# Reordered opening of the first layer: x loads behind the weights, norms between table steps and evictions, adaLN blocks spread over later stages

**Trace summary.** How to read it: one execution, slowest core, us unless ns; L and a number is a source line. 1 busy time by engine, 2 the same in 40 slices (tenths; PEclk the granted TensorE clock), 3 DMA queues, 4 the chain that set the end, 5 groups by cost and what they waited for, 6 DMA issues and landing times.

```text
span 2214.8 us, 38296 instructions; the slowest of 8 cores (2197.8 to 2214.8 us)
## 1 busy us (share of the span) xinstructions
PE 1957.2 (88%) x13512; PEld 1070.4 (48%) x13512; DVE 1267.7 (57%) x2907; ACT 919.3 (42%) x1847; POOL 156.1 (7%) x203
## 2 busy tenths in 40 slices
PE   1367979997999988999998997999799999999997
PEld 0134435553554545555554553555355555555553
DVE  5773788882456357664345288888245623434356
ACT  3762653444437343442117464445443732121203
POOL 1002001000100001110000100100000000000000
PEclk9979989998999989999999998999899999999999
DMA  9877211211742247655446422210263222222214
GB/s 191 192 136 108 51 21 26 39 24 72 138 112 39 41 83 133 122 104 87 76 97 159 106 50 40 39 33 17 73 137 112 39 39 39 39 39 39 39 20 154
DMA packets 156444, 171.87 MB, mean 78 GB/s; under 512 B 7712, under 2 KB 151200, under 8 KB 156128
## 3 DMA queue, kind: packets, MB, share of 16 engines
q0 software_dynamic: 91728, 99.40, 28.0%
q1 hardware_dynamic: 31088, 50.71, 7.1%
q10 hardware_dynamic: 33440, 19.31, 3.3%
HBM read 225.32 MB, written 32.96 MB: 117 GB/s over the span
## 4 chain that ended last, share of the span: by engine, by line
PE 68%; DVE 17%; DMA 7%; issue 4%; ACT 3%; ACTq 1%; DVEq 0%; POOL 0%; POOLq 0%
PE ps L354 52%; DVE sb_arena L1209 12%; PE ps L355 7%; DMA sb_wts<-w_ada 3%; PE ps L573 3%; PE ps L580 2%; DMA sb_wts<-w_in 2%; PE ps L472 1%; DVE sb_arena L797 1%; PE ps L376 1%; DVE sb_aux L1209 1%; PE ps L505 1%; PE ps L365 1%; DVE sb_x L1252 1%; DVE sb_bA L797 1%
## 5 line engine op out<-in xcount | busy, mean ns | idle before, releaser
L354 PE MATMUL ps<-sb_hb,sb_wts 128*128 128x416 bf16 (+2 forms) x4480 | 916.3, 345 | 83.2 <-DMA sb_wts<-w_in 29.5
L354 PEld LDWEIGHTS ps<-sb_hb,sb_wts 128*128 128x128 bf16 x4480 | 434.8, 100 | 443.9 <-issue 120.7
L1252 DVE SCALAR_TENSOR_TENSOR sb_x<-ps,sb_mod,sb_x 128x416 f32<-128x416 f32 (+1 forms) x400 | 247.7, 641 | 171.8 <-PE ps L355 171.3
L354 PE MATMUL ps<-sb_bA,sb_wts 128*128 128x416 bf16 (+1 forms) x1680 | 334.0, 339 | 7.2 <-DVE sb_x L1252 5.9
L354 PE MATMUL ps<-sb_bB,sb_wts 128*128 128x416 bf16 (+1 forms) x1680 | 335.0, 340 | 6.0 <-DVE sb_bB L1209 6.0
L1002 ACT ACTIVATE sb_tb<-ps 128x416 bf16<-128x416 f32 (+1 forms) x320 | 156.5, 515 | 345.4 <-PE ps L355 323.5
L354 PEld LDWEIGHTS ps<-sb_bB,sb_wts 128*128 128x128 bf16 x1680 | 164.9, 98 | 136.7 <-issue 9.7
L354 PEld LDWEIGHTS ps<-sb_bA,sb_wts 128*128 128x128 bf16 x1680 | 164.4, 98 | 136.9 <-issue 9.7
L355 PE MATMUL ps<-sb_hb,sb_wts 128*128 128x416 bf16 (+3 forms) x640 | 220.0, 344 | 0.0
L1209 DVE TENSOR_TENSOR sb_arena<-sb_arena,sb_s5c 128x512 f32<-128x512 f32 (+1 forms) x276 | 169.4, 646 | 14.3
L967 ACT ACTIVATE sb_hb<-sb_x 128x416 bf16<-128x416 f32 (+1 forms) x200 | 91.4, 532 | 166.7 <-DVE sb_x L1252 127.7
(11 more groups left out here) (146 smaller groups left out, 1735.6 us busy)
## 6 DMA issues: line engine op xcount, KB each, us to landing
sb_wts<-w_ff POOLq DMA_DIRECT2D x64, 512.0 KB, 7.4
sb_wts<-w_ada POOLq DMA_DIRECT2D x48, 512.0 KB, 8.2
sb_wts<-w_in POOLq DMA_DIRECT2D x40, 512.0 KB, 7.6
sb_x<-xT SPq DMA_DIRECT2D x8, 1664.0 KB, 20.6
sb_wts<-tctab POOLq DMA_DIRECT2D x16, 640.0 KB, 4.2
xs<-sb_x SPq DMA_DIRECT2D x4, 1664.0 KB, 6.2
sb_x<-xs SPq DMA_DIRECT2D x4, 1664.0 KB, 16.4
yT<-sb_x SPq DMA_DIRECT2D x4, 1664.0 KB, 6.1
```

The costliest lines, as they stand in the source:

```text
L354: h.matmul(bank[:, 0:tn], lhsT=wts[:, s, k, 128 * mm:128 * mm + 128], rhs=bufk(src, k, t0, tn), start=(k == 0), stop=False)
L1252: done(h.scalar_tensor_tensor(out=x[:, m, 0:hc], in0=p[:, 0:hc], scalar=mod[:, gate + m, 0:1], in1=x[:, m, 0:hc], op0=ALU.mult, op1=ALU.ad ...
```

**Timings so far.**

| | before |
|---|---|
| time, median of 3 runs | 2233.97 us (2224.3 to 2462.05) |
| profiled execution, its own time | 2216.4 us |
| its span on the slowest core (core 2) | 2214.8 us |
| spans of all cores | 2197.8 to 2214.8 us |
| PE busy | 1957.2 us (88%) |
| DVE busy | 1267.7 us (57%) |
| ACT busy | 919.3 us (42%) |
| PE's share in the 40 slices, first eight | 1 3 6 7 9 9 7 9 tenths |
| DVE's share in the same slices | 5 7 7 3 7 8 8 8 tenths |

**Task.**

```python
for l in range(DEPTH):                                   # DEPTH = 2, D = 1024
    mod = silu(c) @ w_ada[l] + b_ada[l]                  # 6*D columns
    sh1, sc1, gt1, sh2, sc2, gt2 = split(mod, 6)
    h = rmsnorm(x, g_norm1[l]) * (1.0 + sc1) + sh1
    pu, pv, ps, pga, pgb = split(h @ w_in[l], 5)         # U, V, S, GA, GB
    y_a = gelu(pu) * causal_chunk_mix(rmsnorm(gelu(pv), g_v[l]), w_spatial[l], b_spatial[l])
    y_b, h_last = s5_branch(ps, ...)                     # diagonal complex scan, then GELU and a GLU
    merged = sigmoid(pga) * y_a + sigmoid(pgb) * y_b
    x = x + gt1 * (merged @ w_out[l])
    h = rmsnorm(x, g_norm2[l]) * (1.0 + sc2) + sh2
    x = x + gt2 * (square(relu(h @ w_ff1[l])) @ w_ff2[l])
y = rmsnorm(x, g_final)
```

**Change tried.** The adaLN blocks 4 to 11 of the first layer leave the S stage: they follow V, U, GA and GB, one behind each half, the last two behind the first half of GB, and they take their turn in the three slots like all other blocks. The S tiles begin when the first half of the S weights is there. The tiles x 1 to x 3 are loaded one after another, behind the S weight halves; the second S half and the first V block wait for x loads. On PE the statistics of the next tile come after two output blocks instead of four, from tile 2 on. On DVE and ScalarE the table steps, norms and evictions of the opening are put in another order, and the eviction of S tile 0 is cut in two.

```diff
@@ order of the weight blocks @@
-        ada = [] if l == 0 else [10, 11]
+        ada = list(range(4, 12)) if l == 0 else [10, 11]
         seq += [("S", l, 0), ("S", l, 1)]
-        if l == 0:
-            seq += [("ada", 0, b) for b in range(4, 12)]
...
-def weight_slots():
-
-    out, n = [], 0
-    for name, l, b in SEQ:
-        if name == "ada" and l == 0 and b >= 4:
-            out.append(0)
-        else:
-            out.append(n % NWS)
-            n += 1
-    return out
...
@@ -414,16 +397,16 @@
             stat(N, 0)
             for b in range(4):
                 ada(0, b)
-            slots = [weights(("S", 0, 0)), weights(("S", 0, 1))]
+            slots = [weights(("S", 0, 0))]
             for ti in UP:
-                s_tile(0, slots, ti, 0, 4)
+
+                m0 = 4 if ti < 2 else 2
+                s_tile(0, slots, ti, 0, m0)
                 if ti + 1 < 5:
                     stat(N, ti + 1)
-                if ti:
-                    ada(0, 3 + 2 * ti)
-                s_tile(0, slots, ti, 4, 8)
-                if ti < 4:
-                    ada(0, 4 + 2 * ti)
+                if ti == 0:
+                    slots.append(weights(("S", 0, 1)))
+                s_tile(0, slots, ti, m0, 8)
 
         def fd3_norm_and_s(l):
             slots = [weights(("fd3", l, 0)), weights(("fd3", l, 1))]
@@ -1151,16 +1134,29 @@
         e.wait_ge(const_ld, const_ld.at("all"))
         for_states, for_features = first_act_s(e, h), first_act_c(e, h)
         advance(for_states, 3)
-        advance(for_features, 6)
+        advance(for_features, 1)
         norm_b(N, UP, 0)
         advance(for_features, 2)
         norm_squares(N, UP, 1)
-        for j in range(1, 5):
-            norm_root(N, UP, j)
-            norm_b(N, UP, j)
-            if j < 4:
-                norm_squares(N, UP, j + 1)
-                advance(for_states, (0, 2, 3, 2)[j])
+        advance(for_features, 1)
+        norm_root(N, UP, 1)
+        norm_b(N, UP, 1)
+        advance(for_features, 2)
+        norm_squares(N, UP, 2)
+        advance(for_features, 1)
+        norm_root(N, UP, 2)
+        advance(for_features, 1)
+        norm_b(N, UP, 2)
+        norm_squares(N, UP, 3)
+        advance(for_states, 2)
+        norm_root(N, UP, 3)
+        norm_b(N, UP, 3)
+        norm_squares(N, UP, 4)
+        advance(for_states, 1)
+        norm_root(N, UP, 4)
+        advance(for_states, 1)
+        norm_b(N, UP, 4)
+        advance(for_states, 3)
         for l in range(DEPTH):
             states(l)
             v_stage(l)
@@ -1266,14 +1262,12 @@
             if ti == 4:
                 resid_samples(name, l, 0, 8)
 
-        def s_evac(ti):
+        def s_evac(ti, m0=0, m1=8):
             t0, tn = TT[ti]
-            if ti == 0:
-                own(("gw", 0, 1, 7))
             if ti == 3:
                 own(("wc", 0, 1, 8))
                 e.wait_ge(act_done, act_done.at(("wc", 0, 1, 8)))
-            for m in range(8):
+            for m in range(m0, m1):
                 e.wait_ge(mm_done, mm_done.at(("S", 0, m, ti)))
                 done(h.tensor_copy(out=bufk(bA, m, t0, tn), in_=pst_of["S", 0, m, ti][:, 0:tn]), ("S", 0, m, ti))
 
@@ -1495,25 +1489,32 @@
         N = ("n1", 0)
         advance(gen_dve(e, h, 0, [("a", 0)]), 1)
         for_states, for_features = gen_dve(e, h, 0, [("s", 1)]), gen_dve(e, h, 0, [("c", 1)])
-        advance(for_states, 3)
-        advance(for_features, 6)
+        advance(for_states, 4)
+        advance(for_features, 2)
         e.wait_ge(const_ld, const_ld.at("all"))
         for b in range(4):
             modulation(0, b)
         norm(N, UP, 0)
+        advance(for_states, 1)
         advance(for_features, 2)
-        for ti in range(1, 5):
-            norm(N, UP, ti)
-            advance(for_states, (0, 1, 1, 2, 0)[ti])
-            s_evac(ti - 1)
-            if ti > 1:
-                modulation(0, 1 + 2 * ti)
-            modulation(0, 2 + 2 * ti)
-            advance(for_states, (0, 1, 2, 0, 0)[ti])
+        s_evac(0, 0, 4)
+        advance(for_features, 1)
+        norm(N, UP, 1)
+        advance(for_features, 1)
+        s_evac(0, 4, 8)
+        advance(for_features, 2)
+        norm(N, UP, 2)
+        s_evac(1)
+        advance(for_states, 1)
+        norm(N, UP, 3)
+        s_evac(2)
+        advance(for_states, 2)
+        norm(N, UP, 4)
+        advance(for_states, 2)
+        s_evac(3)
         s_evac(4)
-        modulation(0, 11)
         for l in range(DEPTH):
-            later = [] if l == 0 else [10, 11]
+            later = list(range(4, 12)) if l == 0 else [10, 11]
 
             def mod_due():
                 if later:
@@ -1576,11 +1577,14 @@
 
         def load(n):
             key = SEQ[n]
-            s = SLOT[n]
-            if s in SLOT[:n]:
-                before = max(j for j in range(n) if SLOT[j] == s)
-                e.wait_ge(mm_done, mm_done.at(freed(SEQ[before])))
+            s = n % NWS
+            if n >= NWS:
+                e.wait_ge(mm_done, mm_done.at(freed(SEQ[n - NWS])))
             name, l, b = key
+            if key == ("S", 0, 1):
+                e.wait_ge(x_ld[1], x_ld[1].at("first"))
+            if key == ("V", 0, 0):
+                e.wait_ge(x_ld[3], x_ld[3].at("first"))
             if name == "tc":
                 for i in range(2):
                     e.wait_ge(tab_st[i], tab_st[i].at(("tc", l)))
@@ -1646,11 +1650,11 @@
             src = ac_d[0:1, 8 * g:8 * g + 8, :, :].rearrange("o k i n -> o (k i n)")
             h.dma_start(out=arena[16 * g:16 * g + 16, :], in_=src.to_broadcast([16, 2048])).then_inc(car_ld.sem, car_ld.dma(0))
 
-        e.wait_ge(w_ld[2], w_ld[2].at(("ada", 0, 2)))
+        e.wait_ge(w_ld[1], w_ld[1].at(("S", 0, 0)))
         h.dma_start(out=xt(1), in_=cols(xT3, 1)).then_inc(x_ld[1].sem, x_ld[1].dma("first"))
-        e.wait_ge(w_ld[0], w_ld[0].at(("ada", 0, 3)))
+        e.wait_ge(w_ld[2], w_ld[2].at(("S", 0, 1)))
         h.dma_start(out=xt(2), in_=cols(xT3, 2)).then_inc(x_ld[2].sem, x_ld[2].dma("first"))
-        e.wait_ge(w_ld[1], w_ld[1].at(("S", 0, 0)))
+        e.wait_ge(x_ld[2], x_ld[2].at("first"))
         h.dma_start(out=xt(3), in_=cols(xT3, 3)).then_inc(x_ld[3].sem, x_ld[3].dma("first"))
         for i in range(2):
             e.wait_ge(tab_st[i], tab_st[i].at("x"))
```

More of the change, by code:

```diff
@@ L116 @@
 SEQ = weight_sequence()
-def weight_slots():
-    out, n = [], 0
-    for name, l, b in SEQ:
-        if name == "ada" and l == 0 and b >= 4:
-            out.append(0)
-        else:
-            out.append(n % NWS)
-            n += 1
-    return out
-SLOT = weight_slots()
 def build_nc():
@@ L348, in weights @@
             used[0] += 1
-            e.wait_ge(w_ld[SLOT[n]], w_ld[SLOT[n]].at(key))
-            return SLOT[n]
+            e.wait_ge(w_ld[n % NWS], w_ld[n % NWS].at(key))
+            return n % NWS
         def project(bank, s, mm, src, t0, tn, key):
```

**Effect.** The kernel now needs 1.6% less time.

The changed kernel takes 2193.54 us (median of 4 runs, 2192.28 to 2194.62). Beside the kernel before the ratio is 0.984, 95% interval 0.9803 to 0.9878; before stands there on two executions only, 2224.3 and 2233.97 us. A second comparison in a later session, with five executions of before, gave 2196.13 us and 0.9888 (0.9869 to 0.9908). So the change gains between 1 and 2%: 36 us of 2229 by the first comparison, 25 us of 2222 by the second. Medians, means and ratios leave out executions in which one die of the chip ran at a lower clock.

What follows compares the result with a forecast made beforehand. The prediction took the opening as bound by loads until the S tiles start, then by DVE work and small adaLN loads; -50 us there and +5 for moved blocks gave -45, so 2188 us, range 2168 to 2216.

Steps and rivals of the forecast that it cites:

- The first S matmul at 62 to 65 us instead of 86: First layer's opening: starting on the first S weight half alone moves the first S matmul from 86.30 to 62 to 65 us.
- DVE paces the rest up to the states: First layer's opening: from the first S matmul on, DVE work sets the pace until the states start.
- 84 us of DVE work and 10 of waits behind the first S matmul: Opening: of 124.8 us DVE work, less about 2.5 for modulations, 84 remain at 62 us, plus some 10 of waits.
- states at 155 to 165: End of the opening: the states start at 155 to 165 us instead of 210.47, a gain of about 50 us.
- The work term: Opening, behind the first S matmul: 84 us of DVE work remain before the states.
- the term for the waits: Opening, behind the first S matmul: some 10 us of waits for the later, chained x loads and the last tile.
- The moved adaLN blocks cost 5 us: Later first-layer stages: eight blocks of 1.0 us move in; charge 5 us, 2.5 for modulations inside the scan, 2.5 for the rest.
- the wait for the V scales: TensorE's 14.2 us wait, set by DVE, forecast to help swallow most of the moved adaLN blocks' cost.
- this gap, with 8 us of load: Second GB half: two adaLN blocks stand ahead, its weight load starts only when the first half has ended, about 8 us.
- slow case: Opening and scan: late x loads hold every norm, missing GB weights delay the scan; no opening gain, 2245 us; slower: chance 0.03.
- -50 + 5 = -45 us: Whole kernel: about 50 us gained in the opening, 5 us charged for the moved adaLN blocks, leading to 2188 us.
- Faster by over 2%: Whole kernel: outcome given chance 0.49, against 0.48 for within 2% and 0.03 for slower.

**Why the prediction was too large in its gain.**

**Main cause.** The kernel became faster because its opening became shorter: the states of the first layer start at 170.5 us instead of 208.4 (median of the cores), and of these 37.9 us 26 are left at the end of the traces, 28 to 30 in the mean of all executions. The new order of table steps, norms and evictions has the largest part, 17 to 18 us at the end: with it put back alone on DVE and ScalarE the states start at 182.4 us and the kernel takes 0.9945 of before. With the adaLN blocks moved alone the states start 19.7 us earlier, yet the kernel stays at 0.9992 of before, as the blocks cost in their new places most of what they no longer cost in the old. The new loads have the smallest part: with the loads put back alone the states start at 174.8, and the kernel takes 0.9898. What order and loads would bring without the moved blocks was not measured.

**The first S matmul at 62 to 65 us instead of 86: right.** It runs at 62.10. These 24 us alone would have gained little: with the loads put back it runs at 71.80 and the states start only 4 us later; with the order on DVE and ScalarE put back it runs at 79.04, waiting for the norm.

**DVE paces the rest up to the states: right. 84 us of DVE work and 10 of waits behind the first S matmul, states at 155 to 165: too early, this step failed first.** They start at 171.2 on the slowest core. DVE was busy 87.3 us from the first S matmul on, and idle for 21.8 of 109.1. The work term was nearly met, with 5 us in it of another kind; the term for the waits was the worse one: 10 us forecast, 21.8 measured. Two things were missed:

- 5 us of DVE time that the sum didn't hold; without them the 87.3 us would be about 82. The load of the sample states is issued when DVE has finished the last norm, which the new order sets ahead of the last table steps; so GpSimd's four products on these states run at 142.8 to 150.5 us, beside those steps. Two groups of DVE products take 4.53 and 3.43 us in place of 1.29 each, and the last S tile waits for them. With that load held back the states start at 163.6 (168.6 with the whole change in the same session). With the order on DVE and ScalarE put back the load is issued at 168.79 us, behind the last table step, and the groups take 1.29 us each. In the kernel before, GpSimd did this work from 204.95 us on, where DVE had only short casts to do. The Trainium skill, page "SBUF — State Buffer", section "SBUF: two separate sides", calls the port pair that DVE and GpSimd share an exclusive lock, taken also by a DVE instruction with two SBUF inputs when the GpSimd instruction reads SBUF, so that one of the two waits for the whole instruction of the other. The trace agrees: the products that lengthened read two SBUF operands, each ends 0.54 or 0.55 us after a GpSimd product ends, and in the run with the load held back DVE's casts from PSUM beside the same GpSimd products take their usual 0.57 us.
- The tail. Tile 3 can't be evicted before the last table step, whose scratch lies in the same columns, and tile 4 can't start before tile 3 leaves the banks. So 15.2 us of TensorE work (156.0 to 171.2) stand behind DVE's last table step, and DVE is busy for 7.5 us of them. The prediction put one sum of 10 us for all of DVE's waits, where this tail alone holds 7.7 us idle. The other 14.1 us lie ahead of it, in short waits of at most 3.0 us, most of them for ScalarE.

**The moved adaLN blocks cost 5 us: too little, 12 in the traces (8 to 10 by the mean over all executions), the second miss next to the opening.** The first two blocks were indeed swallowed by the wait for the V scales: from the start of V to the end of the first U half before takes 111.0 us (231.9 to 342.9) and after 110.8 (193.1 to 303.9). The next four were not; from there to the end of the first GB half before takes 119.7 us (to 462.6) and after 124.8 (to 428.7). The gap between the GB halves costs 13 us, of which the S5 output gives back 6, because its wait for the last states falls from 11.3 to 4.2 us. The prediction had this gap, with 8 us of load, and held that the wait behind it would cover most of it. Two things were missed. The first S5 table comes late too, through the slot of the first GB half, which makes the gap 12 us of waiting and not 8. And the scan isn't independent of the gap, which the prediction had named only for its slow case: it waits for state copies that ScalarE makes between evictions of the second GB half, and stood still for 8.8 us. With the two blocks taken out of the gap these waits were gone and the GLU stage started 8.2 us earlier (5.0 against a second trace of the change), though behind another gap that this edit opened.

**The sum.** Forecast were -50 + 5 = -45 us; by the traces it is -38 + 12 = -26, by the mean over all executions -28 to -30, by the ratios -25 and -36. That the time, 2193.5 us, is close to the 2188 forecast is in part luck: the forecast was reckoned from a median of 2234 us for before, where the comparisons rest on 2229 and 2222. Faster by over 2% was given the greater chance by a hair, and the gain is under 2%.

**The slow case, x loads so late that every norm waits: did not come.** x 2 is issued at 80.90 us and x 3 at 88.53, each behind a landing, and norms did wait for x, ScalarE 8.0 us in two waits. The opening still gained 37.9 us.

**What to carry to other kernels.**

A block that is moved out of a stage where TensorE waits goes on costing where it lands, in its own time and in the slot that it takes. With n slots, look at every pair of weight blocks that are needed together or directly one after the other, and count when the last load behind the moved block can start; here the same two small adaLN blocks opened a gap in each of three places (between the GB halves 12 us, before the output projection 13.9, before the last down projection 7.8).

Before slack is counted as cover for a gap, follow what the slack's engine itself waits for: the scan looked independent of TensorE, yet hung on evictions of the very stage that was delayed. And when steps change places, ask which background work is released by them and beside what it now runs: here the last norm, set ahead of the last table steps, released a load, and GpSimd's work on it cost those steps 5 us.

**What the runs showed of the hardware.**

fp32 products on GpSimd and on DVE, both with two SBUF operands, stretch each other: four DVE products of 128 x 512 took 7.96 us beside GpSimd's and 2.58 us without, and GpSimd's own four took 7.5 us beside DVE's products and 6.7 beside its casts from PSUM (spans of GpSimd are rough). On all eight cores the two DVE groups took 4.5 to 4.7 and 3.4 us.

The ratio of one and the same pair of kernels came out as 0.984 in one session and 0.9888 in another, with intervals that just overlap; the first rests on two executions of before. A difference below half a per cent between kernels should be read from several runs made side by side. The time of the slowest core can also hide what the cores' median shows: with the adaLN blocks moved alone the one fell by 0.1%, the other by 0.3%.
